# An encoder block on 8 cores: first loads reordered, own keys of twelve tiles moved beside the values, the norm row loaded early

### What does this kernel compute?

```python
def _layer(x, norm_g, w_in, ret_log_decay, q_norm_g, k_norm_g, attn_sink, w_ret_o, w_attn_o, w_out):
    h = _rmsnorm(x, norm_g)
    rq, rk, rv, rg, aq, ak, av, ag, mr, ma = _split_columns(jnp.einsum('bsd,de->bse', h, w_in))
    ...
    ret = _group_norm(_bidir_retention(rq, rk, rv, ret_log_decay))
    y_r = jnp.einsum('bse,ed->bsd', jax.nn.silu(rg) * ret, w_ret_o)
    att = _window_attention(aq, ak, av, attn_sink)     # aq, ak RMS-normed per head
    y_a = jnp.einsum('bse,ed->bsd', jax.nn.silu(ag) * att, w_attn_o)
    merged = jax.nn.sigmoid(mr) * y_r + jax.nn.sigmoid(ma) * y_a
    return x + jnp.einsum('bsd,de->bse', merged, w_out)

def _retention_dir(q, k, v, log_gamma, include_diag):   # per head, in chunks C of 128 rows
    kv = jnp.einsum('bnjhd,jh,bnjhe->nbhde', kc, k_dec, vc)
    def step(state, kv_c):
        return state * chunk_decay + kv_c, state
    _, prev = lax.scan(step, jnp.zeros((B, H, dk, dv), f32), kv)
```

### What does the change do?

It has four parts. (1) SP's four small loads (decay rates and gains, position vector, decay positions, masks) go to POOL's queue, around the identity; SP starts with the first row tile and then the two halves of the key weights. ACT makes the exponentials after the first tile's square and copy, DVE makes its four table products after the scaling of the weights and the second cast, and PE does the first key step before the second tile's transposes. (2) For the first 16 tiles the keys rotate over six PSUM banks and the casts run up to four tiles ahead, not two. (3) The norm gain row `g_tile` gets another place in the arena and is loaded at scan step 28, and `ms` of an own tile is made a pair of tiles ahead, the first two before the last `kevac`. (4) Of the 16 own key products only four stay in the own-tile loop (every fourth step); twelve go into the stage of values, two ahead of the first state product, one between the two, and nine in the loops of the values; ACT's copies follow, and `pb_copy` now stands ahead of `v_copy`.

```diff
@@ arena and banks
-    g_tile = A(192, 4096, F32)
+    g_tile = A(32, 4096, F32)
...
+    def kp_bank(t):
+        return banks[(0, 1, 2, 3, 6, 7)[t % 6]] if t < NOWN else banks[t % 2]
@@ prog_sp, prog_pool
     def prog_sp(e):
-        e.dma_start(out=small_sb[:, 1024:NSMALL], in_=small_d[:, 1024:NSMALL]).then_inc(ld_small, 16)
-        e.dma_start(out=cvec, in_=cvec_d).then_inc(ld_cvec, 16)
-        e.dma_start(out=ctab, in_=const_d[:, 0:256].rearrange("p (n c) -> p n c", n=2)).then_inc(ld_ctab, 16)
-        e.dma_start(out=cmask, in_=cmask_d).then_inc(ld_cmask, 16)
         e.dma_start(out=xbuf[0], in_=x_d[128 * NOWN:128 * (NOWN + 1), :]).then_inc(x_in[0], 16)
...
     def prog_pool(e):
+        e.dma_start(out=small_sb[:, 1024:NSMALL], in_=small_d[:, 1024:NSMALL]).then_inc(ld_small, 16)
         e.dma_start(out=ident, in_=const_d[:, CIDX["ident"] * 128:(CIDX["ident"] + 1) * 128]).then_inc(ld_ident, 16)
+        e.dma_start(out=cvec, in_=cvec_d).then_inc(ld_cvec, 16)
+        e.dma_start(out=ctab, in_=const_d[:, 0:256].rearrange("p (n c) -> p n c", n=2)).then_inc(ld_ctab, 16)
+        e.dma_start(out=cmask, in_=cmask_d).then_inc(ld_cmask, 16)
...
+            if t == 28:
+                e.dma_start(out=g_tile, in_=small_d[:, SM_NG:SM_NG + 1024]).then_inc(ld_gt, 16)
...
-        e.wait_ge(kp_done, NST)
-        e.dma_start(out=g_tile, in_=small_d[:, SM_NG:SM_NG + 1024]).then_inc(ld_gt, 16)
@@ prog_act (tables(): the eleven exponentials that stood ahead of square(0), unchanged)
         square(0)
         copy_xT(0)
+        tables()
...
+            if u == NOWN:
+                e.wait_ge(hn_done, NOWNX)
             e.activation(out=hT_dst(OWN_ORDER[u]), in_=tp_bf[u % 2], func=AF.Copy).then_inc(hT_done, 1)
...
-            if u >= 2:
-                k_copy(u - 2)
+            if u % 4 == 2:
+                k_copy(u // 4)
...
         for q in range(8):
             j_copy(q)
-        v_copy(0)
-        v_copy(1)
+        k_copy(4)
+        k_copy(5)
         for q in range(8, 16):
             j_copy(q)
-        v_copy(2)
+        k_copy(6)
         pb_copy(NOWN - 1)
...
+        for j in range(NOWN):
+            if j >= 1 and j + 6 < NOWN:
+                k_copy(j + 6)
+            if j >= 2:
+                pb_copy(NOWN - j)
             v_copy(j)
@@ prog_dve (cast moved up unchanged; scale_wk is the old weight loop in two halves)
+        cast(0)
...
+        e.wait_ge(dv_set, 1)
+        scale_wk(0)
+        scale_wk(1)
+        cast(1)
         e.wait_ge(ac_set, 11)
...
-                            in0=banks[t % 2].rearrange("p (h c) -> p h c", h=4),
+                            in0=kp_bank(t).rearrange("p (h c) -> p h c", h=4),
...
+        def own_ms(u):
...
-        cast(1)
+        cast(2)
+        cast(3)
+        cast(4)
         kscale(0)
         for t in range(NST):
             if t >= 1:
                 kevac(t - 1)
-            if t + 2 < NST:
+
+            if t + 4 < NOWN + 2:
+                cast(t + 4) if t >= 1 else None
+            elif NOWN <= t and t + 2 < NST:
                 cast(t + 2)
...
+        own_ms(0)
+        own_ms(1)
         kevac(NST - 1)
...
         for i in range(NOWNX // 2):
+            for u in (2 * i + 2, 2 * i + 3):
+                if u < NOWNX:
+                    own_ms(u)
             own_hn(2 * i)
             own_hn(2 * i + 1)
             jevac(NST // 2 - 9 + i)
@@ prog_pe
-            if t >= 2:
+            if t >= NOWN:
                 e.wait_ge(kw_done, t - 1)
+            elif t >= 6:
+                e.wait_ge(kw_done, t - 5)
...
         xtrans(0)
-        xtrans(1)
         for t in range(NST):
             kproj(t)
+            if t == 0:
+                xtrans(1)
...
-            if j >= 3:
-                proj_k(j - 3)
+            if 3 <= j and j % 4 == 3:
+                proj_k(j // 4)
...
-        for part in range(2):
-            proj_v(0, part)
-        for part in range(2):
-            proj_v(1, part)
         e.wait_ge(je_done, NST // 2)
+        proj_k(4)
+        proj_k(5)
         s_product(1)
-        for part in range(2):
-            proj_v(2, part)
+        proj_k(6)
         s_product(0)
-        for j in range(3, NOWN):
+        for j in range(NOWN):
+            if j >= 1 and j + 6 < NOWN:
+                proj_k(j + 6)
             proj_v(j, 0)
-            if j == 3:
-                kv_back(0)
-            if j == 4:
-                kv_back(2)
             proj_v(j, 1)
-            kv_back(1 if j == 3 else j - 1)
+            if j >= 1:
+                kv_back(j - 1)
```

63 lines of the change are left out of this document (29 added, 34 removed).

### What does the profiler show before the change?

How to read it: one execution, slowest core, us unless ns; L and a number is a source line. 1 busy time by engine, 2 the same in 40 slices (tenths; PEclk the granted TensorE clock), 3 DMA queues, 4 the chain that set the end, 5 groups by cost and what they waited for, 6 DMA issues and landing times.

```text
span 1265.4 us, 23456 instructions; the slowest of 8 cores (1262.7 to 1265.4 us)
## 1 busy us (share of the span) xinstructions
PE 1177.9 (93%) x7164; PEld 589.9 (47%) x7164; DVE 710.8 (56%) x1402; ACT 599.6 (47%) x1043; POOL 275.6 (22%) x272
## 2 busy tenths in 40 slices
PE   3999999999999899897899999889797999999998
PEld 2444444444444455454555655334343444444443
DVE  3555555555655542446555554558577777776233
ACT  5844444444444467464434444346455656564200
POOL 0000010000000111221414131556113323233400
PEclk9999999999999899999999999999799999999999
DMA  8787878887867435604000002400081300000853
GB/s 249 202 209 174 194 191 186 189 194 191 198 181 182 133 103 70 98 7 62 2 1 2 1 2 40 68 7 1 1 116 29 58 2 2 2 2 23 212 216 150
DMA packets 46343, 124.84 MB, mean 99 GB/s; under 512 B 4112, under 2 KB 10896, under 8 KB 46224
## 3 DMA queue, kind: packets, MB, share of 16 engines
q1 hardware_dynamic: 25392, 88.19, 22.1%
q0 software_dynamic: 20832, 35.16, 19.4%
HBM read 149.58 MB, written 8.39 MB: 125 GB/s over the span
## 4 chain that ended last, share of the span: by engine, by line
PE 79%; issue 7%; DVE 7%; ACT 4%; POOL 1%; DMA 1%; DVEq 0%; SPq 0%; ACTq 0%; POOLq 0%
PE ps_all L1372 39%; PE ps_all L1398 15%; PE ps_all L1386 13%; PE ps_all L1725 2%; PE ps_all L1407 2%; PE ps_all L1738 2%; ACT arena L620 1%; DMA arena<-w_in 1%; POOL arena L578 1%; DVE arena L1276 1%; ACT ps_all L877 1%; PE ps_all L1747 1%; DVE arena L1211 1%; PE ps_all L1416 1%; PE ps_all L1553 1%
## 5 line engine op out<-in xcount | busy, mean ns | idle before, releaser
L1372 PE MATMUL ps_all<-arena 128*128 128x512 bf16 (+1 forms) x2832 | 624.7, 371 | 9.2 <-DVE arena L1345 7.3
L1372 PEld LDWEIGHTS ps_all<-arena 128*128 128x128 bf16 x2832 | 266.1, 98 | 277.2 <-issue 24.6
L1398 PE MATMUL ps_all<-arena 128*128 128x512 bf16 x896 | 213.6, 382 | 5.2 <-DVE arena L1017 2.8
L1386 PE MATMUL ps_all<-arena 128*128 128x512 bf16 x896 | 214.3, 383 | 0.0
L626 ACT ACTIVATE arena<-ps_all 128x1024 bf16<-128x1024 bf16 x64 | 65.5, 1024 | 201.6 <-PE ps_all L1407 200.7
L620 ACT ACTIVATE arena<-arena 128x1024 bf16<-128x1024 f32 x130 | 136.7, 1052 | 22.5 <-DVE arena L1041 9.1
L1276 DVE TENSOR_TENSOR arena<-ps_all,arena 128x512 bf16<-128x512 f32 x192 | 123.3, 684 | 36.2 <-ACT ps_all L877 35.3
L1398 PEld LDWEIGHTS ps_all<-arena 128*128 128x128 bf16 x896 | 87.6, 98 | 113.4 <-issue 10.6
L1386 PEld LDWEIGHTS ps_all<-arena 128*128 128x128 bf16 x896 | 85.8, 99 | 92.4 <-issue 3.0
L877 ACT ACTIVATE ps_all<-ps_all 128x512 f32<-128x512 f32 x192 | 104.4, 579 | 40.7 <-PE ps_all L1725 39.7
L1001 DVE TENSOR_TENSOR arena<-ps_all,arena 128x512 bf16<-128x512 f32 x112 | 77.0, 688 | 77.0 <-PE ps_all L1386 77.0
(11 more groups left out here) (146 smaller groups left out, 1166.6 us busy)
## 6 DMA issues: line engine op xcount, KB each, us to landing
arena<-x SPq DMA_DIRECT2D x146, 512.0 KB, 5.1
arena<-xT POOLq DMA_DIRECT2D x48, 256.0 KB, 6.2
out<-arena SPq DMA_DIRECT2D x16, 512.0 KB, 2.6
arena<-w_in POOLq DMA_DIRECT2D x6, 1024.0 KB, 11.6
arena<-w_in POOLq DMA_DIRECT2D x3, 2048.0 KB, 18.5
arena<-w_in POOLq DMA_DIRECT2D x8, 384.0 KB, 11.2
arena<-w_in SPq DMA_DIRECT2D x2, 1024.0 KB, 10.9
arena<-w_ret_o POOLq DMA_DIRECT2D x1, 2048.0 KB, 17.9
```

The lines of the kernel that those rows point to most:

```text
L1372: ins = e.matmul(out, lhsT=lhs(k), rhs=rhs(k), start=(k == 0), stop=(k == n - 1))
L1386: ins = e.matmul(banks[t % 2], lhsT=xT[t % NXT][:, k, :], rhs=wk_g[:, k, :], start=(k == 0), stop=(k == 7))
L1398: ins = e.matmul(banks[2 + c % 2], lhsT=xb[gi % 2][:, j, 128 * kk:128 * (kk + 1)], rhs=kw[gi % 2][:, j, :], start=(j == 0), stop=(j == NOW ...
```

### What were the times without the change?

| | |
|---|---|
| median of 3 runs | 1270.18 us (1269.43 to 1318.22) |
| profiled execution, its own time | 1267.27 us |
| its span, slowest core (core 5) | 1265.4 us; the other cores 1262.7 to 1264.5 us |
| PE busy | 1177.9 us, 93% of the span |
| DVE, ACT, POOL busy | 710.8, 599.6, 275.6 us |
| mean granted clock of PE | 0.988 of full speed |
| moved by DMA | 124.84 MB, mean 99 GB/s |

### What was predicted before the run?

PE, busy 93% of the span, bounds the kernel; only gaps can close. Head and first tiles 6.5 plus own tiles and values 11.7 make 18.2 us: 1249.1 from the profile, 1252.0 from the median, taken as 1251; range 1246 to 1261.

### What happened to the run time?

The edit saved 1.5% of the run time.

The changed kernel takes 1250.67 us, the median of four runs (1250.53 to 1251.09), beside 1269.43 for the kernel before. The chip has a slower state, in which the cores of a die show a lower granted clock; some runs of the kernel before (1318.22 here), one of e7 and two of e9 were in it, and medians, ranges and ratios from here on leave them out. The ratio is 0.985, with a 95% interval from 0.983 to 0.987: faster by 1.5%, less than the 2% from which the comparison would call it faster. The forecast was 1251. The profiled execution took 1250.63 us with a span of 1248.7 on core 2 (the eight cores 1243.9 to 1248.7), at a mean granted clock of 0.990 there; PE is busy for 1176.8 us, as before.

What follows compares the result with a forecast made beforehand.

Steps and rivals of the forecast that it cites:

- The last weights then land at 15.4 ... The second key step starts at 22.1, not 25.40: Head: earlier weights, then scaling, casts and table products, bring the second key step to 22.1; fourth gains 3.3 us.
- the 2.56 us of table products: Head: DVE's four table products, moved ahead of the third cast, delay it by 2.56 us, to 20.3.
- The load order: Head: without SP's four small issues first, idle DMA time vanishes; valued at 0.9 us, ends 0 and 1.84.
- The sixteen first tiles: Fourth to sixteenth key step: casts ahead with six banks make twelve tiles take 26.1 us, not 29.35; 3.2 gained.
- Own tiles and values: Scan's end to first query product: of 13.7 us lost, 2.0 remain; gain 11.7, ends 6.7 and 13.2.
- The first state product: In the values, it needs `j_copy`, starting only two key products ahead; 0.5 us lost over both state products.
- (a): Rival, chance 0.10: the head is bound by its transfers and gives only 2.5 us; 1255 us.
- (b): Rival, chance 0.06: small loads land late on POOL's queue, masks holding DVE's weight scaling; 1255 us at 4 late.
- (c): Rival, chance 0.10: own tiles, losing 12 key products as cover, become bound by the ACT-DVE dependency ring; 1261 us.
- (d): Rival, chance 0.03: in the values, `pb_copy` ahead of `v_copy` makes `kv_back` wait each loop; 26 us lost, 1277.
- (f): Rival, chance 0.06: at the own tiles' start the early norm row does nothing, `jevac` being last; 1255 us.
- (e): Rival, chance 0.07: half speed falls away elsewhere too, in the retention behind; 1244 us or below.

Runs made afterwards that it cites:

- e7: Changed kernel with part 4 undone: all 16 own key products back in the own-tile loop, `kv_back` in the old order; 1257.75 us.
- e9: e3 with key factors made after the readout, ACT copying before squares taken three tiles ahead in the first 16, one own key product moved later; 1245.55 us.
- e4: Changed kernel with part 2 undone: two key banks, casts two tiles ahead, third cast behind `kscale(0)`; 1256.52 us.
- e12: Changed kernel keeping its six key banks, but casts only two tiles ahead, the third behind the first key factors; 1256.15 us.
- e10: Kernel before with part 2 alone: six banks for the first 16 tiles, casts up to four tiles ahead; 1262.32 us.
- e3: e1 with ACT's exponentials ahead of the first square and DVE's four table products ahead of the first cast again; 1249.87 us.
- e1: Changed kernel with the four small loads put back as the first DMAs of SP's queue; 1250.78 us.
- e11: Changed kernel with two key banks in the first 16 tiles, casts still up to four tiles ahead; 1251.34 us.
- e5: Changed kernel with the norm gain row loaded late again, after the scan's last key step; 1255.38 us.
- e8: Kernel before with part 3 alone: gain row loaded at scan step 28, `ms` two tiles ahead; 1263.80 us.
- e6: Changed kernel with `ms` of the own tiles back in place beside each `own_hn`, gain row still early; 1261.04 us.

### Why was the prediction right, and where it was not?

**The size** came out within 0.4 us, and that is partly luck: 1251 was taken between two bases. From the profiled execution the forecast was 1249.1 and the measured one 1250.63: 0.6 short in the head, 0.4 in the scan and 0.8 behind the query product, 0.3 over in the middle. From the median of 1270.18, 18.2 us gave 1252.0, 1.3 too much. Of the gain itself, 18.2, the two profiles show 16.6 in the time and the timed runs 18.8.

**The step that failed** is the cause of the second key step's gain, "The last weights then land at 15.4 ... The second key step starts at 22.1, not 25.40". They land at 16.51, and the 3.3 us that this step hands on to the fourth key step have nothing to do with them: e4 and e12, with the new loads, have it at 31.90 and 31.08, e10, with the old ones, at 28.86. The whole gain of the head, 5.75 of 5.92 us, is the third cast ahead of `kscale(0)` and the casts after it. I had named that very mechanism for the tiles from the fourth on, and had not looked for it ahead of them. DVE's 4.66 us of idle time ahead of 23.36 stand in the trace of before, but I read PE's rows there, and those name only the cast. I took the cast to be late because of weights and tables; in truth DVE had been free from 18.7. My chain let the third cast follow the table products at once, so the gain was in the sum under a wrong name. And the 2.56 us of table products on that chain were mis-sized: they cost 0.7 (e3 beside e1), as ACT's copy is next behind them.

**The load order.** I valued it at 0.9 us, "the idle 0.30 of 3 us". It gave nothing (e1), and nor did part 1 as a whole: e10, which lacks it, has its first state step at 58.80, the changed kernel at 59.28 (eight cores). The Trainium skill, DMA: Bandwidth & Descriptors (Issuing engines are not separate DMA queues), has it that only issue time can be saved by another queue; here 1.88 us of issue time were saved and the last weights landed 0.18 later, so not even that counts once the engines behind are at 0.99.

**The sixteen first tiles**, 26.1 forecast and 26.08 measured, are right in size; but I gave the gain to casts and banks as one, and the banks have no part in it: e11, with two, also has 26.08.

**Own tiles and values.** 11.7 forecast, 12.02 measured. The start is right by e5 and e8, the values by e7, and the losses left were 1.6 (2.0 forecast), with the 1.0 at the last `own_trans` at 0.86. The first state product cost less than the 0.5.

**The rivals.** (a) is out from the second key step on: from 30 to 60 us the DMA engines are 0.87 busy and no key step waits for a tile. Up to 17 us it fits: the weights land at 16.3 to 16.5, whatever the order of issue (e1). (b) came true as a fact (masks at 13.81) and cost nothing. (c) is real in e6 and kept away by `ms`, but for the 0.40. (d) is out: no `kv_back` waits. (f) is out by e5. What lies behind the query product is no gain in the two profiles, though one of some 2 us beside e7, e8 and e10, half of it in two shorter waits; (e) had named that place, but half speed as the cause is not shown.

### What carries over to other kernels?

When an engine waits for a short instruction, look at what stands ahead of that instruction on its own engine, and do so for each occurrence, the first one above all: a cast behind a wait for four squares cost 2.4 us at the start (e12), and three times 1.0 after it. Here, running such supply ahead was worth 5.6 us, and reordering loads into DMA engines that were already full was worth nothing. And when filler work is taken out of a loop, first take the round trips out that it covered: the same loop without its `ms` a pair ahead lost 10.2 us (e6).

### What did the runs show of the hardware?

Small loads beside large ones: 81 and 137 KB land 1.9 to 2.2 and 4.2 to 4.7 us after their issue when they go ahead of 3 MB (the kernel before, e1, e3, e8 to e10), and 6.0 to 9.2 and 9.4 to 11.7 us when they go beside them, from POOL's queue or from ACT's (the changed kernel and the others).

PE's slow start need not show in the granted clock. Eight matmuls at 23.10 in the changed kernel take 3.14 us, where 1.89 is usual, in a window with a granted clock of 1.00, while the ones after the wait in e6 take 3.54 at 0.50, the lower of the two levels (length, PE busy, granted clock, DMA share, GB/s). In the kernel before the matmuls at 25.40 are as slow, and there the granted clock is 1.00 up to 26 us and 0.50 from 26 to 28. What slows the matmuls at 1.00 was not tried.

```profile
23.10:26.20 3.10, 3.10 (x13) 1.00 1.03 317
...
547.00:597.00 50.00, 39.44 (x279) 0.90 0.28 43
```

```profile
453.40:456.60 3.20, 3.20 (x8) 0.50 0.00 0
```

Waits of 0.40 to 1.17 us (59.14, 446.45, 456.61 in the changed kernel, 419.00 in e6) were followed by full speed; of 1.80 and 3.08 us (e5, e6), by eight matmuls at half. In the first 50 us behind the query product, where PE waits 1.22, 1.80 and 2.37 us within 17 us, the mean granted clock is 0.90 in the changed kernel; what takes it down there was not tried.
